# A hybrid trunk: folded mLSTM gate weights, interleaved tile pairs, and halves at the ends of two stages

**Profile.** One profiled execution on the slowest core, in us unless ns is written; L12 is line 12 of the kernel. 1 busy time (PEld: TensorE's weight loads), 2 busy tenths in 40 slices (PEclk: granted clock), 3 DMA queues, 4 the chain that ended last, 5 costly groups with the idle time before them and its releaser, 6 DMA issues.

```text
span 1733.1 us, 21515 instructions
## 1 busy us (share of the span) xinstructions
PE 1513.4 (87%) x9424; PEld 1098.9 (63%) x9424; DVE 469.1 (27%) x1027; ACT 152.9 (9%) x380; POOL 36.7 (2%) x83
## 2 busy tenths in 40 slices
PE   4996879999988898788869998988988899888986
PEld 3854367884476577334327867756756488677874
DVE  1567227350146534213111111111111311111113
ACT  1005110000101111011000000000000000000000
POOL 1000000000000100000000000000000000000000
PEclk8996989999989899898989999999999999899998
DMA  9993119868422010274997999999999879999992
GB/s 338 386 392 136 49 50 367 312 216 306 163 107 106 1 49 0 79 260 148 398 392 288 395 393 393 395 394 393 394 395 397 324 295 392 394 394 393 393 396 86
DMA packets 205816, 483.58 MB, mean 279 GB/s; under 512 B 4226, under 2 KB 6683, under 8 KB 205699
## 3 DMA queue, kind: packets, MB, share of 16 engines
q1 hardware_dynamic: 205090, 481.46, 74.4%
q10 hardware_dynamic: 608, 0.47, 0.1%
HBM read 480.86 MB, written 1.05 MB: 278 GB/s over the span
## 4 chain that ended last, share of the span: by engine, by line
PE 68%; DMA 14%; DVE 7%; issue 5%; SPq 4%; ACT 1%; POOL 1%; DVEq 0%; ACTq 0%; POOLq 0%
PE ps L1070 19%; PE ps L1502 11%; DMA ring<-in_moe_w_gate 10%; PE ps L1057 8%; PE ps L1560 6%; PE ps L1518 5%; PE ps L1349 3%; SPq L540 3%; DMA ring<-in_moe_w_down 2%; PE ps L1102 2%; PE ps L1570 1%; PE ps L1463 1%; PE ps L1525 1%; DMA ring<-in_mod_w 1%; SPq L537 1%
## 5 line engine op out<-in xcount | busy, mean ns | idle before, releaser
L1070 PE MATMUL ps<-hT,ring 128*128 128x256 f32 x1472 | 328.8, 385 | 11.1 <-DVE hT L1822 9.3
L1070 PEld LDWEIGHTS ps<-hT,ring 128*128 128x128 f32 x1472 | 282.5, 193 | 53.9 <-DVE hT L1822 10.2
L1502 PE MATMUL ps<-arena,ring 128*128 128x208 f32 (+1 forms) x1792 | 294.1, 326 | 2.3 <-DMA ring<-in_moe_w_gate 2.3
L1502 PEld LDWEIGHTS ps<-arena,ring 128*128 128x128 f32 x1792 | 291.1, 190 | 5.0 <-DMA ring<-in_moe_w_gate 4.6
L1518 PE MATMUL ps<-ring,arena 128*32 128x256 f32 x1792 | 122.5, 432 | 62.4 <-issue 62.4
L1057 PE MATMUL ps<-ring,arena 128*128 128x512 f32 x368 | 161.3, 600 | 1.9 <-DVE arena L1952 1.9
L1560 PE MATMUL ps<-arena,ring 128*128 128x208 f32 (+1 forms) x896 | 149.3, 327 | 1.7 <-DMA ring<-in_moe_w_down 1.7
L1560 PEld LDWEIGHTS ps<-arena,ring 128*128 128x128 f32 x896 | 145.2, 190 | 2.8 <-DMA ring<-in_moe_w_down 2.0
L1518 PEld LDWEIGHTS ps<-ring,arena 128*32 128x32 f32 x1792 | 66.9, 124 | 117.8 <-issue 90.0
L1057 PEld LDWEIGHTS ps<-ring,arena 128*128 128x128 f32 x368 | 70.9, 193 | 91.9 <-issue 89.8
L1788 DVE SCALAR_TENSOR_TENSOR arena<-ring,cond,arena 128x512 f32<-128x512 f32 x140 | 105.2, 752 | 5.0
(11 more groups left out here) (314 smaller groups left out, 1069.3 us busy)
## 6 DMA issues: line engine op xcount, KB each, us to landing
ring<-in_moe_w_gate SPq DMA_DIRECT2D x56, 2048.0 KB, 19.5
ring<-in_moe_w_up SPq DMA_DIRECT2D x56, 2048.0 KB, 22.1
ring<-in_moe_w_down SPq DMA_DIRECT2D x56, 2048.0 KB, 19.6
ring<-in_mod_w SPq DMA_DIRECT2D x24, 2048.0 KB, 16.3
ring<-in_mlstm_w_in SPq DMA_DIRECT2D x8, 2048.0 KB, 8.3
ring<-in_attn_w_in SPq DMA_DIRECT2D x6, 2048.0 KB, 19.7
ring<-in_ffn_w_gate SPq DMA_DIRECT2D x5, 2048.0 KB, 13.1
ring<-in_ffn_w_up SPq DMA_DIRECT2D x5, 2048.0 KB, 12.4
```

The lines of the kernel that those rows point to most:

```text
L1070: ins = pe.matmul(dst, w[:, k, c * P:(c + 1) * P], hT[:, k, :], start=(k == 0), stop=(k == KT - 1))
L1502: ins = pe.matmul(dst, weights_in[:, k, ft * P:(ft + 1) * P], xq[:, k, base:base + w], start=(k == 0), stop=(k == KT - 1))
```

**Timings so far.**

| what | before |
| --- | --- |
| median of 3 runs | 1737.97 us (1736.64 to 1738.95) |
| profiled execution, its own time | 1734.87 us |
| span of the profile | 1733.1 us |
| TensorE matmul busy | 1513.4 us (87%) |
| VectorE busy | 469.1 us (27%) |
| ScalarE busy | 152.9 us (9%) |
| read from HBM | 480.86 MB, 278 GB/s over the span |
| chain that ended last | TensorE 68%, DMA 14%, VectorE 7% |

**Task.**

```python
def mlstm_layer(h, w_in, conv_w, conv_b, w_q, w_k, w_v, w_gate, b_gate, skip, norm_g, w_out):
    x_m, z = jnp.split(h @ w_in, 2, axis=-1)
    xp = jnp.pad(x_m, ((0, 0), (MLSTM_CONV - 1, 0), (0, 0)))
    conv = sum(xp[:, j:j + S] * conv_w[j] for j in range(MLSTM_CONV)) + conv_b
    x_c = jax.nn.silu(conv)
    # headwise: block-diagonal, 4x4 blocks
    q = headwise(x_c, w_q); k = headwise(x_c, w_k); v = headwise(x_m, w_v)
    gates = jnp.concatenate([q, k, v], axis=-1) @ w_gate + b_gate     # 6144 -> 8
    i_pre, f_pre = gates[..., :NH], gates[..., NH:]
    hh = mlstm_cell(q, k, v, i_pre, f_pre)       # per head: scores, gate weights, values
    hh = head_layernorm(hh, norm_g)
    return ((hh + skip * x_c) * jax.nn.silu(z)) @ w_out

# every sub-layer
h = modulate(rmsnorm(x, g[0]), shift, scale)
x = x + gate * rmsnorm(y, g[1])
```

**Change tried.** It has six parts.

- The gate weights are folded with the q, k and v blocks in the first stage (`spread_gates`, `fold_gates`), so the gate products read x_c and x_m: two for each tile, and no v in transposed form.
- Projection, convolution and the q, k, v products go by pairs of tiles, interleaved, with the products three pairs behind (`AHEAD`).
- Rows of gates are made by matmuls with one column broadcast as stationary operand (`rows_of`), in place of diagonal matrices that VectorE wrote.
- The gates' chain of small steps stands between `m_scores(0)` and the first z tiles. The head's weights are turned between the two z halves.
- The output projection begins per head; the last head is turned before the third chunk.
- At the end, sums, squares and the gate's product go by token halves.

```diff
@@ pe_program
-            def project(matrix, chunks, lhs, free, between=None):
+            def rows_of(dst, column):
+                return pe.matmul(dst, column.broadcast_to([P, P]), ident[:], start=True, stop=True)
...
+            def project(matrix, chunks, lhs, free, ahead=None):
...
-                    if between and first == chunks[2][0]:
-                        between()
+                    if ahead:
+                        ahead(chunks.index((first, n)))
...
+            def spread_gates(pair):
+                if pair:
+                    pe.wait_ge(fold_taken, 2)
+                else:
+                    pe.wait_ge(spreads_ready, 1)
+                    pe.wait_ge(tables_ready, 1)
+                for i in range(2):
+                    o = 2 * pair + i
+                    pe.matmul(ps[:, 4 + i, 0:3 * IT * 2 * MH], spreads[:, o].rearrange("p g i -> p (g i)"),
+                              w_gates.rearrange("p k n -> p (k n)"), start=True, stop=True).then_inc(spread_full, 1)
...
-            for j in range(4):
-                mlstm_in(j)
-            def gate_products(t):
...
-                for m, src in enumerate((xm[:, t, PAD:PAD + S], k_in[:, t], vT2[:, t % 2])):
...
-                pe.matmul(b[:, 0:S], blocks[:, 2], xt, start=True, stop=True)
...
+            def qkv_pair(p):
+                pe.wait_ge(xc_ready, p + 1)
...
+                values, queries, pair_keys = [bank() for _ in range(3)]
+                for i in range(2):
+                    t = 2 * p + i
+                    pe.wait_ge(bd_ready, t + 1)
...
+                    for q in range(TT):
+                        v_ins = pe.matmul(values[:, i * S + q * P:i * S + (q + 1) * P], xt[:, q * P:(q + 1) * P], blocks[:, 2],
+                                          start=True, stop=True)
+                    q_ins = pe.matmul(queries[:, i * S:(i + 1) * S], blocks[:, 0], xc[:, t], start=True, stop=True)
+                    k_ins = pe.matmul(pair_keys[:, i * S:(i + 1) * S], blocks[:, 1], xc[:, t], start=True, stop=True)
...
+                    for m, src in enumerate((xc[:, t], xt)):
+                        ins = pe.matmul(ps[32 * m:32 * m + 2 * MH, 4 + m, 0:S], w_gates[:, 2 * m * IT + t, :], src,
+                                        start=(t == 0), stop=(t == IT - 1))
+                    ins.then_inc(bd_read, 1)
+            for p in range(IT // 2 + AHEAD):
+                if p < IT // 2:
+                    mlstm_in(p // 2, p % 2)
+                if p >= AHEAD:
+                    qkv_pair(p - AHEAD)
...
-            for h in range(MH):
-                m_scores(h)
-                scored = u.n
-                mlstm_in(4 + h)
-                if h:
-                    m_turn(h - 1)
-                m_values(h, scored)
-            m_turn(MH - 1)
-            broadcast_gate(5)
-            pe.wait_ge(m_out_ready, MH)
-            project("mlstm_out", [(k, DK) for k in range(0, IT, DK)], xc, 5, partial(broadcast_gate, 6))
+            m_scores(0)
...
...
+            m_weights(0)
+            m_scores(1)
+            m_values(0)
+            for h in range(1, MH):
+                if h > 1:
+                    m_scores(h)
+                mlstm_in(4 + h, 0)
+                m_weights(h)
+                mlstm_in(4 + h, 1)
+                m_turn(h - 1)
+                m_values(h)
+            def ahead_of_head(h):
+                if h == 0:
+                    broadcast_gate(2)
+                    pe.wait_ge(num_taken, MH)
+                if h == 2:
+                    m_turn(MH - 1)
+                    broadcast_gate(3)
+                pe.wait_ge(m_out_ready, h + 1)
+            project("mlstm_out", [(k, DK) for k in range(0, IT, DK)], xc, 5, ahead_of_head)
@@ dve_program
+            def fold_gates(pair):
...
+            for p in range(IT // 2 + AHEAD):
+                if p < IT // 2:
+                    conv_pair(p)
+                if AHEAD <= p < IT // 2 + AHEAD - 1:
+                    take_pair(p - AHEAD)
...
+            def gated_sum(t):
+                dve.wait_ge(moe_done, t + 1)
+                dve.tensor_tensor(last_gated[t], y_sum[:, t], gate_bc, ALU.mult)
+                dve.wait_ge(sq_ready, sums.n + t + 1)
+                dve.tensor_scalar(var[:, t:t + 1], sq_sum[:, t:t + 1], 1.0 / D, EPS, ALU.mult, ALU.add).then_inc(var_ready, 1)
...
-                variance(t)
-            for t in range(TT):
-                add_output(y_sum[:, t], t, powers.n - 1 + t, False)
+                dve.wait_ge(rstd_ready, powers.n + t + 1)
+                dve.scalar_tensor_tensor(out=x[:, t], in0=last_gated[t], scalar=rstd[:, t:t + 1], in1=x[:, t],
+                                         op0=ALU.mult, op1=ALU.add).then_inc(x_new, 1)
```

More of the change, by code:

```diff
@@ L45 @@
 CHUNK = 64
+BDS = 3
 EPS = 1e-6
@@ L97, with fills_after_x @@
 FILLS["x_m"] = FILLS["ffn"] + FT + 2 + KT // 2
-FILLS["qkv"] = FILLS["x_m"] + 8
-FILLS["cell"] = FILLS["qkv"] + 2 * IT
+FILLS["cell"] = FILLS["x_m"] + IT // 2 + 3 * IT // 2
 FILLS["moe"] = FILLS["cell"] + 6 * MH + 2 + KT // 2 + 2
+AHEAD = 3
+def fills_after_x(p):
+    return FILLS["x_m"] + p + 1 + 3 * max(p - AHEAD, 0)
 def fills_after_z(h):
-    return FILLS["cell"] + (6 * h - 2 if h else 0) + 3
+    return FILLS["cell"] + (6 * h + 2 if h else 3)
 EJ = FE // WC
@@ L285, in trunk @@
         hid = area(FT * S, after_acc).rearrange("p (k s) -> p k s", k=FT)
+        fold = area(4 * 3 * IT * 2 * MH, after_acc + 3 * P).rearrange("p (o k n) -> p o k n", o=4, n=2 * MH)
+        spreads = area(4 * P).rearrange("p (o g i) -> p o g i", o=4, i=4)
         PAD = CONV - 1
@@ L381, in trunk @@
         xn_ready = sem("xn_ready")
-        diag_ready = sem("diag_ready")
+        gate_cols = sem("gate_cols")
+        a_cols = sem("a_cols")
+        num_taken = sem("num_taken")
         y_full = sem("y_full")
@@ L398, in trunk @@
         gates_full = sem("gates_full")
+        bd_read = sem("bd_read")
+        spreads_ready = sem("spreads_ready")
+        spread_full = sem("spread_full")
+        fold_taken = sem("fold_taken")
+        fold_ready = sem("fold_ready")
         gates_T_clear = sem("gates_T_clear")
@@ L765, in act_program @@
             output_to_input(2, 7)
-            for j in range(4):
-                act.wait_ge(conv_ready, j + 1)
-                for t in range(4 * j, 4 * j + 4):
+            for p in range(IT // 2):
+                act.wait_ge(conv_ready, p + 1)
+                for t in range(2 * p, 2 * p + 2):
                     ins = act.activation(xc[:, t], xc[:, t], ACT.Silu, bias=conv_b(t))
@@ L1034, in transposes_x, with broadcast_gate @@
                 transposes(xn, xn_ready, TT * n)
-            def broadcast_gate(diagonals):
-                pe.wait_ge(diag_ready, diagonals)
+            def rows_of(dst, column):
+                return pe.matmul(dst, column.broadcast_to([P, P]), ident[:], start=True, stop=True)
+            def broadcast_gate(n):
+                pe.wait_ge(gate_cols, n // 2 + 1)
                 for i in range(2):
                     b = bank()
-                    pe.matmul(b, ones[:], scratch[:, i * 512:(i + 1) * 512], start=True, stop=True).then_inc(u_full, 1)
-            def project(matrix, chunks, lhs, free, between=None):
+                    for j in range(4):
+                        k = 4 * i + j
+                        ins = rows_of(b[:, j * P:(j + 1) * P], gate_c[:, n, k:k + 1])
+                    ins.then_inc(u_full, 1)
+            def project(matrix, chunks, lhs, free, ahead=None):
                 pe.wait_ge(t_free, free)
@@ L1085, in pe_program @@
             for j in range(2, EARLY):
+                spread_gates(j - 2)
                 mod_product(0, j, j)
@@ L1169, in pe_program @@
             mod_turn(3)
-            broadcast_gate(2)
+            broadcast_gate(1)
             pe.wait_ge(u_free, u.n - 2)
@@ L1181, in pe_program, with mlstm_in @@
             pe.wait_ge(u_free, u.n)
-            def mlstm_in(j):
+            def mlstm_in(j, g):
                 i = chunk("mlstm_in", j * WC)
                 w = slot_up(i % SLOTS)
[L1186 to L1192, removed]
-                mlstm_in(j)
-            def gate_products(t):
-                pe.wait_ge(u_free, FILLS["qkv"] + 2 * (t + 1))
-                if t == 0:
+                b = bank()
+                for c in range(2):
+                    ins = up_tile(b[:, c * S:(c + 1) * S], w, 2 * g + c)
+                ins.then_inc(u_full, 1)
@@ L1233, in pe_program @@
-            for t in range(TT):
-                pe.wait_ge(diag_ready, 3 + t)
-                pe.matmul(ps[:, 4 + t], ones[:], diag_m, start=True, stop=True).then_inc(cum_full, 1)
+                    pe.wait_ge(fold_ready, 1)
+                values, queries, pair_keys = [bank() for _ in range(3)]
+                for i in range(2):
+                    t = 2 * p + i
+                    pe.wait_ge(bd_ready, t + 1)
+                    blocks = bd[:, t % BDS]
+                    xt = xm[:, t, PAD:PAD + S]
```

(123 more changed lines are left out.)

42 lines of the change are left out of this document (15 added, 27 removed).

**After the run.** New time over old: 0.9709, so faster.

| what | before | after |
| --- | --- | --- |
| median | 1737.5 us (4 runs, 1736.6 to 1739.0) | 1687.2 us (4 runs, 1684.8 to 1689.3) |
| ratio after to before | | 0.9709, 95% interval 0.9692 to 0.9726 |
| profiled execution, its own time | 1734.9 us | 1687.6 us |
| span of the profile | 1733.1 us | 1685.8 us |
| TensorE matmul busy | 1513.4 us | 1496.9 us |

The kernel became 50.4 us faster by the medians and 47.3 us by the two profiled executions; the forecast was 45 us, 1693 us with a range of 1682 to 1708 us.

The account below looks back on a forecast made before the run. In the mLSTM the span was taken as TensorE's work plus waits for VectorE. Savings of 16, 7, 7, 11 and 4 us sum to 45 us: 1738 - 45 = 1693 us, range 1682 to 1708 us.

Parts of the forecast that it names:

- That a saving ahead of the experts goes through to the end: Experts' stream starts after the output projection's first chunk, so time saved ahead should shift everything behind it one for one.
- The x projection, convolution and q, k, v products: Projection to gates, 46.7 us: 27 us of matmuls and 4 us of bank waits left, 16 us saved.
- The gates' chain: 588.3 to 602.3 us, 14 us: matmuls of about 4 us stay with some 3 us of waits, 7 us saved.
- The heads: Values wait 9.5 us for turned weights: 8 us off, 1 given back for weights late to their earlier turn, 7 saved.
- The end of the cell and of the kernel: Cell's last 14.6 us become gate rows and a later turn, 11 us saved; kernel's last 10 us become about 6, 4 saved.
- The folding in the first stage: Folding the gate weights lies in the first stage's wait for DMA and costs nothing.
- The way to the other side: TensorE waits out each pair's convolution and copies, about 7 us eight times: 56 us back, near 1749 us; slower: 0.025.

**Why the forecast was right, and where its terms were not.**

**The cause of the outcome.** The kernel became 50.4 us faster (1737.5 to 1687.2 us), mainly because TensorE no longer waits for VectorE in the mLSTM. From the end of the q, k, v and gate products to the start of the output projection it was busy 98.1 of 123.2 us before and 85.3 of 88.3 us after: 35 us, 22 of them waits and 13 mostly the same products at a higher granted clock (0.59 and 0.69 in the two serial parts before, 1.00 after). With the order of three things put back at once (gates' chain first, weights turned after both z halves, output projection after all heads) and all products left as they are, the kernel took 1712.0 us; about 23 us of the gain is that order. Put back one by one they cost 6.8, 9.7 and 9.4 us, 25.9 us in all, which agrees within the noise. In the trace with all three put back this part took 112.5 us, 24 us more than after the change; the other 11 of the 35 us were not separated. TensorE idled for 6.3 us of them. What else changed there is, above all, that rows are made without VectorE's diagonal matrices; what that gave is not shown.

**That a saving ahead of the experts goes through to the end: right.** The forecast was that the experts' part follows the mLSTM one for one, although it reads weights at 393 to 397 GB/s most of the time. It began 45.8 us earlier and took 2.8 us longer; with the three orders put back it began 26.0 us later than in the changed kernel and took 2.0 us longer. So shifts of this size were not absorbed. The part's length varies from 921 to 928 us over all kernels traced, and small shifts can vanish in that: with the dropped gate product and v product put back the experts began 4.5 us later and the last spread product ended at 1677.2 us, as in the changed kernel (1677.1 us). Whether a few microseconds go through is not shown.

**The x projection, convolution and q, k, v products: right in kind, too large.** The forecast took 16 us off, leaving 27 us of products and 4 us of waits beside the projection. Measured: 9.5 us off, 104.0 to 94.5 us. The waits were near, 4.8 us at the last three pairs, 3.8 us of them for VectorE to empty banks and 1.1 us for GpSimd's blocks. The step that failed is the size of the products: 31 us (8 pairs of 3.88 us) and not 27, mostly because dropping one gate product in three saved nothing. The trace of before showed it: its 96 gate products, though 401 ns each, were busy for 10.4 us together, and the 64 of after are busy for 9.7 us.

```profile
L1203 PE MATMUL ps<-arena,w_gates 128*8 128x256 f32 x96 | 10.4, 401 | 6.3 <-DVE arena L2004 6.3
```

A third product for each tile, put back as bare work, left the period of a pair at 11.00 us against 10.99 us: the three write three strips of 32 partitions and run beside each other, 0.54 us for three as for two. The Trainium skill, page "TensorEngine Tiling (Array Packing)", section "Key Properties", says that different tiles can execute matmuls in parallel; by that, the trace agrees. The transposed v product was real work: with both put back the stretch took 100.4 us, 5.9 us longer. So dropping the v product is most of the 9.5 us, and the interleaving took little off: TensorE idled 6.0 us in this stretch before and 4.9 us after.

**The gates' chain: right in kind, too small.** Forecast 7 us, measured 10.2 us. The waits left were 1.3 us and not 3 us. And the chain's matmuls, which the forecast let stand with 4 us, became quicker: at a granted clock of 0.69 the two that made the rows from diagonal matrices took 2.1 us each, 4.2 us together, and the eight that do so now take 1.8 us at 1.00. The clock made that difference, not the diagonal matrices: with the chain put ahead of the scores again, at a clock of 0.69, the same eight took 3.8 us. The stretch was then 27.4 us in place of 21.1 us, 3.7 us of it more waiting and 2.6 us more time for the same products; before the change it was 31.3 us.

**The heads: right in kind, too small.** Forecast 7 us, measured 11.9 us. The waits fell from 9.5 to 1.7 us, as forecast. What the sum left out is that TensorE's products behind such a wait were slow: the four values groups took 14.5 us before and 10.3 us after, with a granted clock of 0.62 to 0.65 behind two of the waits, near the lower of its two levels (0.5, which is 1.2 GHz), and 1.00 everywhere after.

**The end of the cell and of the kernel: right.** The forecast replaced the 14.6 us ahead of the output projection by rows and one later turn, 11 us less; measured 12.8 us less. Begun per head, the projection starts 1.8 us after the last values product. Of the 14.6 us before, TensorE idled for 8.9 us, and the gate's rows took 3.8 us at a granted clock of 0.50 (1.8 us after). Working by token halves at the end of the kernel saved 4.3 us with 4 forecast; the last sum ends 5.5 us after the last spread product and not 10.0 us (6 forecast).

**The folding in the first stage: right.** Making the folded gate weights was forecast to hide in the wait for DMA. No cost shows: the x projection began 1.4 us earlier than before.

**The way to the other side.** The forecast's strongest rival was that three banks for each pair make TensorE wait out each pair's convolution, 56 us in all. It did not happen: it waited 2.7 us at the sixth pair and 1 us each at the seventh and eighth, since for the first five a projection step of 7.1 us covered VectorE's work.

So each part but the dropped gate product acted as forecast, and that the sum, 45 us, came within 3 us of the profiled 47.3 us is in part luck: one term was 6.5 us too large and three were 3, 5 and 2 us too small; the rest, 1.4 us gained at the start and 2.8 us lost in the experts' part, is within what those parts vary by from kernel to kernel. The common fault of the terms for the gates' chain and the heads was to count waits by their length alone.

**What to carry to other kernels.**

Where one engine sets the time, look for the places in which it waits for a short chain on another engine, and put independent work of its own there: here scores, z tiles and half a projection did it, and 23 us came from order alone. Count such a wait as more than its length, for the products right behind it may run at half the clock. Before pricing a product that is dropped, compare the group's busy time with its count times the mean of one (here 10.4 us for 96 products of 401 ns): products into separate strips of partitions may share their time.

**What the runs showed of the hardware that was not expected.**

The granted clock behind a wait is not the same from one profiled execution to the next. After waits of 4.0 us with about 1 us of TensorE work in them, the same three 512-column products ran at 0.50 to 0.62 in one kernel (4.5 to 5.5 us) and at 1.00 in another (2.7 us). The sixth pair of tiles, behind a wait of 2.7 us, took 4.1 us in the changed kernel and in two of those with one order put back, and 7.0 and 7.1 us in two others, though the order of TensorE's products is the same in all five up to that place; with a third gate product it took 7.1 us, at 0.56. The Trainium skill, page "TensorE: Matmul & The Clock Gate", section "What's actually happening", says that how many matmuls run slowly at a kernel's start is variable from run to run; these traces show the like in the middle of a kernel. For a comparison it means that stages behind waits differ by 2 to 3 us with no cause in the code.
Three gate products with 8 stationary columns each took the time of two, 0.54 us, and a stationary operand made of one column read 128 times ran like any other: eight such matmuls took 1.8 us at full clock.
